# An encoder layer's mix stage: step sizes by column groups, decay rows by way of device memory, and a later last query copy

## What was changed

The step-size products are turned round: `wdt` is stationary (32 columns), `hT` moves (256 columns), and the eight row blocks go to four groups of 32 PSUM partitions. ScalarE copies the four partial sums to SBUF, and after the first `z` unit two products with a matrix of four stacked identities add them up and transpose them. The running sums are written with four products instead of six, their transposes are float32 instead of three bfloat16 parts. The transposed sums (32 rows of 256) are stored to device memory, and eight transfers on the SyncE queue each read four rows back to all 128 partitions, in two SBUF buffers that take turns; `seg` on TensorE is gone, and `seg_mask` reads SBUF. Scores of head 0 start when three of the five key and query copies are in; the transposes of the last query pair come after the first gate unit, their copy after the first exponentials. The attention branch's first unit waits for the last head's output ahead of its eighth product instead of ahead of its first. The diff, cut:

```diff
...
+        acs_d = nc.dram_tensor("acs_rows", [32, SEQ], F32, kind="Internal").ap()
         bank = [ctx.enter_context(nc.psum_tensor(f"bank{i}", [P, 512], F32)) for i in range(8)]
...
         nacs = sb("nacs", [P, TT, 32])
-        acsT = sb("acsT", [96, SEQ], BF16)
+        acsT = sb("acsT", [32, SEQ])
         prm = sb("prm", [P, P])
         dske = sb("dske", [8, P])
-        acsP = sb("acsP", [P, TT, 3, 32], BF16, at=place_of["prm"])
-        acsR = sb("acsR", [P, TT, 32], at=place_of["dske"])
-        sel = sb("sel", [96, 32], BF16)
-        identb = sb("identb", [P, P], BF16)
+        sel = sb("sel", [P, 32])
         mix_only = sb("mix_only", [P, UNIT], at=place_of["cst"] + 4 * C_GE)
...
         ropeb = arena[:, 3584:4096].rearrange("p (t n) -> p t n", t=TT)
+        dtp = arena[:, 7168:7424]
+        seg_even = arena[:, 8192:9216]
+        seg_first = over[:, 2560:3584]
+        seg_odd = over[:, 9216:10240]
         xp = arena[:, 8192:9232].rearrange("p (b m l) -> p b m l", b=2, m=2)
...
+        def seg_rows(g):
+            if g == 1:
+                return seg_first
+            return seg_odd if g % 2 else seg_even
...
         w1v = w_mlp1[0].rearrange("e (a p j) n -> e a p (j n)", p=P, j=2)
...
             sp.dma_start(arena[0:4, 0:256], g_ffn[0].rearrange("(a c) -> a c", a=4)).then_inc(row_in, 16)
+            def load_seg(g):
+                sp.dma_start(seg_rows(g), acs_d[4 * g:4 * g + 4, :].rearrange("r l -> (r l)").partition_broadcast(P)).then_inc(seg_in[g % 2], 16)
...
             for n in range(N_MIX):
...
                 sp.dma_start(k_view(mix_slot(n)), mix_src(n)).then_inc(slot_full[mix_slot(n)], 16)
+                if n == U_Q + 1 + RING_MIX:
+                    sp.wait_ge(acs_stored, 16)
+                    load_seg(0)
+                    load_seg(1)
+                if U_G + RING_MIX <= n < U_G + RING_MIX + 6:
+                    g = n - U_G - RING_MIX + 2
+                    sp.wait_ge(seg_masked, 2 * g - 2)
+                    if g == 3:
+                        sp.wait_ge(roped_ready, 5)
+                    load_seg(g)
...
             def first_free(p):
...
                     sp.wait_ge(roped_ready, 5)
+                    sp.wait_ge(seg_masked, NH)
                     sp.wait_ge(yz_ready, 2 * KD)
...
-            def unit(n, rhs=None, tokens=None):
+            def unit(n, rhs=None, tokens=None, last_in=None):
...
                     for k in range(KD):
+                        if last_in is not None and a == 0 and k == KD - 1:
+                            last_in()
                         o = bank[n % 2][:, a * 256:(a + 1) * 256]
...
             pe.wait_ge(prm_taken, 2)
-            for t in range(TT):
-                for k in range(KD):
-                    last = nc.tensor.matmul(bank[6][:, t * 32:(t + 1) * 32], hT[:, k, t * P:(t + 1) * P], wdt[:, k, :],
-                                            start=(k == 0), stop=(k == KD - 1))
+            for k in range(KD):
+                j = k % 4
+                last = nc.tensor.matmul(bank[6][32 * j:32 * (j + 1), 0:SEQ], wdt[:, k, :], hT[:, k, :],
+                                        start=(k < 4), stop=(k >= 4), skip_group_check=True)
+            last.then_inc(dtp_psum, 1)
+            unit(U_Z, rhs=hT)
+            pe.wait_ge(dtp_ready, 1)
+            pe.wait_ge(sel_ready, 1)
+            for t in range(TT):
+                last = nc.tensor.matmul(bank[6][:, 256 + t * 32:256 + (t + 1) * 32], dtp[:, t * P:(t + 1) * P], sel[:, :],
+                                        start=True, stop=True)
             last.then_inc(dt_psum, 1)
-            for n in range(U_Z, U_K):
+            for n in range(U_Z + 1, U_K):
                 unit(n, rhs=hT)
...
             f, b_ = slice(0, NH), slice(NH, 2 * NH)
-            nc.tensor.matmul(bank[7][:, 0:16], m_le, dta[:, 0, f], start=True, stop=True)
-            nc.tensor.matmul(bank[7][:, 16:32], ones, dta[:, 1, b_], start=True, stop=False)
-            nc.tensor.matmul(bank[7][:, 16:32], m_ge, dta[:, 0, b_], start=False, stop=True)
-            nc.tensor.matmul(bank[7][:, 32:48], ones, dta[:, 0, f], start=True, stop=False)
-            nc.tensor.matmul(bank[7][:, 32:48], m_le, dta[:, 1, f], start=False, stop=True)
-            nc.tensor.matmul(bank[7][:, 48:64], m_ge, dta[:, 1, b_], start=True, stop=True).then_inc(acs_psum, 1)
+            sums = bank[7][:, 0:64].rearrange("p (d t h) -> p d t h", d=2, t=TT)
+            nc.tensor.matmul(sums[:, 0], m_le, dta[:, :, f], start=True, stop=False, skip_group_check=True)
+            nc.tensor.matmul(sums[:, 1], m_ge, dta[:, :, b_], start=False, stop=False, skip_group_check=True)
+            nc.tensor.matmul(sums[:, 0, 1, :], ones, dta[:, 0, f], start=False, stop=True, skip_group_check=True)
+            nc.tensor.matmul(sums[:, 1, 0, :], ones, dta[:, 1, b_], start=False, stop=True, skip_group_check=True).then_inc(acs_psum, 1)
             unit(U_Q, tokens=hT)
-            pe.wait_ge(sel_ready, 1)
-            pe.wait_ge(acsP_ready, 1)
-            for t in range(TT):
-                last = nc.tensor.matmul(bank[7][0:96, 256 + t * P:256 + (t + 1) * P],
-                                        acsP[:, t, :, :].rearrange("p a c -> p (a c)"), identb[:, :], start=True, stop=True)
+            pe.wait_ge(acsN_ready, 2)
+            for t in range(TT):
+                last = nc.tensor.transpose(bank[7][0:32, 256 + t * P:256 + (t + 1) * P], acsN[:, t, :], ident)
             last.then_inc(acsT_psum, 1)
...
             unit(U_V, tokens=hT)
-            qk_transposes(4)
...
-            def seg(g):
...
-                for hh in range(2):
-                    h = 2 * g + hh
-                    if h >= 2:
-                        pe.wait_ge(seg_masked, h - 1)
-                    for d in range(2):
-                        r = d * NH + h
-                        last = nc.tensor.matmul(bank[2 + hh][:, d * 256:(d + 1) * 256],
-                                                sel[:, r:r + 1].to_broadcast([96, P]), acsT[:, :],
-                                                start=True, stop=True)
-                    last.then_inc(seg_psum, 1)
...
-            pe.wait_ge(qT_ready, 5)
-            pe.wait_ge(acsT_ready, 1)
-            seg(0)
+            pe.wait_ge(qT_ready, 3)
             scores(0)
...
                 unit(U_G + g, rhs=hT)
+                if g == 0:
+                    qk_transposes(4)
...
                 if g < 7:
-                    seg(g + 1)
+                    if g + 1 in (4, 6):
+                        pe.wait_ge(qT_ready, 4 + (g + 1) // 6)
                     scores(g + 1)
...
-            pe.wait_ge(o_ready, 8)
-            unit(U_BA, rhs=qT)
+            pe.wait_ge(o_ready, 7)
+            unit(U_BA, rhs=qT, last_in=lambda: pe.wait_ge(o_ready, 8))
             pe.wait_ge(ysq_added, 8)
...
             silu(5)
+            act.wait_ge(dtp_psum, 1)
+            nc.scalar.activation(dtp, bank[6][:, 0:SEQ], ACT.Copy).then_inc(dtp_ready, 1)
             for u in range(4):
...
             act.wait_ge(acsT_psum, 1)
-            nc.scalar.activation(acsT[:, :], bank[7][0:96, 256:512], ACT.Copy).then_inc(acsT_ready, 1)
+            nc.scalar.activation(acsT[:, :], bank[7][0:32, 256:512], ACT.Copy).then_inc(acsT_ready, 1)
+            act.wait_ge(acsT_ready, 1)
+            act.dma_start(acs_d[:, :], acsT[:, :]).then_inc(acs_stored, 16)
             for v in range(2, 5):
...
             nc.scalar.activation(vN[:, :, :], bank[U_V % 2][:, :].rearrange("p (t c) -> p t c", t=TT), ACT.Copy).then_inc(unit_taken, 1)
-            qT_copy(4)
...
             seg_exps(0)
+            qT_copy(4)
             for g in range(8):
...
                                        ALU.mult, ALU.mult).then_inc(hT_ready, 1)
-            V.tensor_copy(identb[:, :], ident)
-            link(V.tensor_tensor(sel[:, :], cst[0:96, C_ID:C_ID + 32], cst[0:96, C_ID + 32:C_ID + 64], ALU.add))
-            V.tensor_tensor(sel[:, :], sel[:, :], cst[0:96, C_ID + 64:C_ID + 96], ALU.add).then_inc(sel_ready, 1)
+            V.tensor_reduce(sel[:, :], ident.rearrange("p (j c) -> p c j", j=4), AXX, ALU.add).then_inc(sel_ready, 1)
...
             dve.wait_ge(vec_in, 16 * 7)
-            link(V.tensor_tensor(dtv[:, :, :], bank[6][:, 0:64].rearrange("p (t c) -> p t c", t=TT),
+            link(V.tensor_tensor(dtv[:, :, :], bank[6][:, 256:320].rearrange("p (t c) -> p t c", t=TT),
                                  dtb_b.unsqueeze(1).to_broadcast([P, TT, 32]), ALU.add))
...
             dve.wait_ge(acs_psum, 1)
-            V.tensor_copy(acsN[:, :, :], bank[7][:, 0:64].rearrange("p (t c) -> p t c", t=TT)).then_inc(acsN_ready, 1)
-            V.tensor_scalar(nacs[:, :, :], bank[7][:, 0:64].rearrange("p (t c) -> p t c", t=TT), -1.0, None, ALU.mult).then_inc(acsN_ready, 1)
-            dve.wait_ge(acsN_ready, 2)
-            link(V.tensor_copy(acsP[:, :, 0, :], acsN[:, :, :]))
```

(18 more changed lines are left out.)

## The computation

```python
def token_mixer(h, ...):
    proj = h @ w_in
    z, xbc, dt_f, dt_b, q, k, v, gates = jnp.split(proj, SPLITS, axis=-1)
    ...
    dtf = jax.nn.softplus((dt_f + dt_bias_f).astype(jnp.float32))
    ...
    y = (y_f + y_b + xs * d_skip[:, None]).reshape(b, s, SSM_INNER)
    ...
    br_attn = blocked_attention(q, k, v) @ w_br_attn
    g_s, g_a = jnp.split(jax.nn.sigmoid(gates), N_BRANCHES, axis=-1)
    return (g_s * br_ssm + g_a * br_attn) @ w_out

def ssd_scan(x, dt, A, Bm, Cm):
    ...
    a_cs = jnp.cumsum(a, axis=2)
    seg = a_cs[:, :, :, None] - a_cs[:, :, None, :]
    lmat = jnp.exp(jnp.where(mask, seg, -jnp.inf))
    y_diag = jnp.einsum('bclsgh,bcsghp->bclghp', cb[..., None] * lmat, xr)
    ...
def reference(x, ...):
    x = x + token_mixer(rmsnorm(x, g_mix[l]), ...)
    x = x + moe_ffn(rmsnorm(x, g_ffn[l]), ...)
    return rmsnorm(x, g_final)
```

## Baseline

| | before |
|---|---|
| median of 3 runs | 1238.97 us (1237.17 to 1240.93) |
| the profiled execution's own time / its span | 1240.11 us / 1238.3 us |
| busy over the span: TensorE / VectorE / ScalarE | 1166.6 / 361.1 / 181.5 us |
| 60 to 120 us: TensorE busy, VectorE busy, DMA share | 60.00 us, 18.54 us, 0.43 |
| 120 to 180 us: TensorE busy, VectorE busy, DMA share | 60.00 us, 46.60 us, 0.34 |
| GB/s in slices 9, 10 and 11 of 40 (31 us each) | 272, 349, 426 |
| chain that ended last | TensorE 58%, DMA 39% |

### Its profile

One profiled execution on the slowest core, in us unless ns is written; L12 is line 12 of the kernel. 1 busy time (PEld: TensorE's weight loads), 2 busy tenths in 40 slices (PEclk: granted clock), 3 DMA queues, 4 the chain that ended last, 5 costly groups with the idle time before them and its releaser, 6 DMA issues.

```text
span 1238.3 us, 17071 instructions
## 1 busy us (share of the span) xinstructions
PE 1166.6 (94%) x6739; PEld 584.4 (47%) x6739; DVE 361.1 (29%) x1019; ACT 181.5 (15%) x373; POOL 21.0 (2%) x34
## 2 busy tenths in 40 slices
PE   9999999999999999999989989999999999999996
PEld 7888888888533334333333333333333333333332
DVE  4506788221522223222222222222222222222212
ACT  2122344100311011110000000111110110101102
POOL 0001101000000000000000000000000000000000
PEclk9999999999999999999999999999999999999999
DMA  9943333446999999999999999999999999999995
GB/s 312 314 136 109 130 102 102 173 167 272 349 426 426 427 429 425 428 427 428 429 429 427 429 428 429 427 429 429 428 429 427 430 430 427 429 427 429 429 424 218
DMA packets 69702, 444.74 MB, mean 359 GB/s; under 512 B 6264, under 2 KB 43612, under 8 KB 44285
## 3 DMA queue, kind: packets, MB, share of 16 engines
q1 hardware_dynamic: 66552, 442.52, 87.1%
q10 hardware_dynamic: 3109, 1.64, 0.5%
HBM read 443.10 MB, written 1.05 MB: 359 GB/s over the span
## 4 chain that ended last, share of the span: by engine, by line
PE 58%; DMA 39%; ACT 1%; DVE 1%; issue 1%; ACTq 0%; SPq 0%; POOL 0%; DVEq 0%
DMA ring<-in_w_mlp_dram 38%; PE bank L785 27%; PE bank L534 14%; PE bank L537 4%; PE bank L780 3%; PE bank L767 2%; PE bank L836 1%; ACT arena L1159 1%; PE bank L666 1%; PE bank L656 1%; PE bank L510 1%; PE bank L628 1%; PE bank L696 1%; PE bank L774 1%; DMA prm<-in_conv_w_dram 0%
## 5 line engine op out<-in xcount | busy, mean ns | idle before, releaser
L785 PE MATMUL bank<-ring,arena 128*64 128x512 f32 x3040 | 681.7, 597 | 51.6 <-DMA ring<-in_w_mlp_dram 49.6
L785 PEld LDWEIGHTS bank<-ring,arena 128*64 128x64 f32 x3040 | 206.8, 137 | 474.9 <-issue 365.4
L1537 DVE TENSOR_TENSOR arena<-bank,b1T 128x256 f32<-128x256 f32 x128 | 53.9, 421 | 588.2 <-PE bank L836 585.1
L534 PE MATMUL bank<-hT,ring 128*128 128x256 f32 x544 | 121.1, 383 | 0.0
L534 PEld LDWEIGHTS bank<-hT,ring 128*128 128x128 f32 x544 | 104.4, 192 | 14.5
L1156 ACT ACTIVATE arena<-bank 128x512 f32<-128x512 f32 x32 | 19.1, 597 | 443.1 <-PE bank L785 443.1
L780 PE MATMUL bank<-arena 64*128 64x512 f32 x256 | 63.6, 615 | 0.8 <-ACT arena L1168 0.8
L537 PE MATMUL bank<-ring,hT 128*128 128x256 f32 x288 | 63.8, 380 | 0.0
L537 PEld LDWEIGHTS bank<-ring,hT 128*128 128x128 f32 x288 | 54.2, 190 | 7.1
L767 PEld LDWEIGHTS bank<-slotP,hb 128*128 128x128 bf16 x1488 | 45.2, 98 | 22.9 <-issue 22.7
L767 PE MATMUL bank<-slotP,hb 128*128 128x64 bf16 x1488 | 48.8, 193 | 0.0
(11 more groups left out here) (237 smaller groups left out, 652.6 us busy)
## 6 DMA issues: line engine op xcount, KB each, us to landing
ring<-in_w_mlp_dram SPq DMA_DIRECT2D x186, 2048.0 KB, 32.6
ring<-in_w_in_dram SPq DMA_DIRECT2D x24, 1024.0 KB, 10.8
ring<-in_w_mlp_dram SPq DMA_DIRECT2D x8, 1024.0 KB, 21.2
ring<-in_w_br_attn_dram SPq DMA_DIRECT2D x4, 1024.0 KB, 5.0
ring<-in_w_br_ssm_dram SPq DMA_DIRECT2D x4, 1024.0 KB, 5.0
ring<-in_w_out_dram SPq DMA_DIRECT2D x4, 1024.0 KB, 5.1
xres<-in_x_dram SPq DMA_DIRECT2D x2, 512.0 KB, 4.5
mix_only<-in_w_mlp_dram SPq DMA_DIRECT2D x1, 1024.0 KB, 7.1
```

The lines of the kernel that those rows point to most:

```text
L534: last = nc.tensor.matmul(o, w[:, k, a * P:(a + 1) * P], rhs[:, k, :], start=(k == 0), stop=(k == KD - 1))
L785: return nc.tensor.matmul(bank[b][side * CAP:(side + 1) * CAP, :], tokens, w, start=start, stop=stop, skip_group_check=True)
L1537: step(V.tensor_tensor(o, side(bank[b][:, :]), bias_h.to_broadcast([P, 4, CAP]), ALU.add))
```

## On the chip

Faster: a run takes 0.61% less time than it did.

The changed kernel takes 1230.52 us, median of 5 runs (1230.16 to 1232.46), beside 1239.37 us for the kernel before in the same session: ratio 0.9939, 95% interval 0.9927 to 0.9950, so 0.6% faster. The profiled execution took 1230.72 us with a span of 1228.8 us. Busy times are 1158.3 us on TensorE, 360.6 us on VectorE and 181.6 us on ScalarE.

The account below looks back on a forecast made before the run. TensorE was taken to pace the mix stage, weight transfers the expert stage. Savings of 2.2, 3.5, 0.9, 0.6 and 0.45 us, less 0.1, sum to 7.6 us: 1231.3 us, range 1228.5 to 1235.5.

Parts of the forecast that it names:

- What bounds the kernel: TensorE paces the mix stage, weight transfers the expert stage; a shorter TensorE chain moves the 908 us behind it forward.
- The step sizes: Mix stage: step-size products go from 3.49 us to 0.9 plus 0.44 us as column groups overlap, saving 2.2 us.
- The broadcasts: Mix stage: eight decay broadcasts leave TensorE, 0.60 us each less a 0.16 us tail, 3.5 us together.
- The waits: Mix stage: TensorE's wait for the last query copy, 0.9 us, and most ahead of the attention branch, 0.6 us, go.
- The small terms: Mix stage: two fewer products for the sums give 0.45 us; float32 transposes take back 0.1 us.
- The forecast's way to a slower end: Mix stage: broadcast transfers land some 2 us late in six groups, 12 us wait, about 1243 us; slower 0.05.
- the little reserve that was forecast: Mix stage: VectorE waits 0.98 us for each settled group's broadcast, so stands a group shorter by 0.44 us, little spare.

Follow-up runs that it names:

- the second set of timed runs: The changed kernel, unaltered, timed again beside the kernel before: 1229.90 us (4 runs) beside 1237.66 us, ratio 0.9933.

## Looking back

### Why the prediction was right, and where its sizes were off

The forecast was 1231.3 us, faster, and 1230.52 us was measured.

What bounds the kernel: the forecast said that TensorE sets the pace of the mix stage, the weight transfers that of the expert stage, and that a shorter TensorE chain moves the whole expert stage forward. This held. From the first step-size product to the first expert's first product TensorE took 262.38 us before and 254.60 us after, and the expert stage from there to its last product 909.03 and 908.95 us. The experts' weight loads, which those products release, were issued just as much earlier as the first expert began. The 7.78 us less on TensorE are the main cause of the gain: 7.78 of 1239 us is a ratio of 0.9937, and two sets of timed runs gave 0.9939 and 0.9933.

The step sizes: the forecast took 3.49 us before, 0.9 + 0.44 us after, 2.2 us saved, on the ground that products in different column groups overlap. The rows show 1.00 + 0.36 us, 2.13 us saved, of which 0.10 us is lost again in the weight products around them, now cut in two. The two new parts were each taken some 0.1 us wrong, in opposite directions. With all eight products put into one group they took 3.57 us, and the kernel 1234.3 us. The Trainium skill, "TensorEngine Tiling (Array Packing)", Tiling Modes, says that tiles work independently and can run their products in parallel. The runs agree: 3.57 against 1.00 us for the same eight products, a factor of 3.6 from four groups.

The broadcasts: forecast 3.5 us for eight sets of four products. With just these put back, as work nobody waits for, the stretch grew by 3.51 us and a turn of the loop went from 10.29 to 10.73 us. In the two first traces their eight sets come to 3.52 us.

The waits: forecast 0.9 us at the first head and 0.6 us at the attention branch. From the kernel before to the changed one, less the broadcasts, the rows give 0.94 and 0.74 us, so the second was taken somewhat too small. With the old order of the last query copy and the attention branch put back alone, the stretch grew by 1.89 us, 1.14 at the first head and 0.74 at the branch. The idle time itself was 0.69 and 0.47 us both times. The rest is the pipeline that drains and fills around a wait and, in that run, 0.2 us more in the first turn of the loop.

The small terms: two products fewer gave 0.45 us as forecast (1.36 to 0.91 us), and the float32 transposes took back 0.09 us. One weight unit, that ahead of the running sums' transposes, became 0.17 us shorter, which the forecast didn't name and no run explains. Together the rows make 2.03 + 3.52 + 0.94 + 0.74 + 0.45 - 0.09 + 0.17, which with 0.02 of rounding and small differences are the 7.78 us. That the forecast's 7.6 comes so close is in part luck: its step sizes were 0.17 us too large, its waits 0.18 us too small.

What could have taken it back did not. The forecast's way to a slower end was decay rows that land some 2 us late. In the loop they landed 1.6 to 3.8 us ahead of their use, and VectorE never waited for them: the margin is there but small. VectorE had the little reserve that was forecast: 9.69 us for a turn of TensorE's 10.29.

The forecast of 7.6 us against 8.85 us of difference between the medians: the rows give 7.78 us, the interval of the ratio reaches from 6.2 to 9.0 us, and the second set of timed runs gave 7.8 us. The spans of the two first traces differ by 9.5 us, and 2.14 us had come about before the first changed product; 0.5 us were lost again behind the last product of the experts. In the kernel before, TensorE's granted clock was 0.50, that is 1.2 GHz, at 42 to 44 us, and in the changed kernel's first trace it was not; in its second trace it was, at 12 to 14 us. The stretch of products in which the fall lies took 15.61 us with it and 14.02 us without, 1.6 us. Ahead of the fall at 42 us TensorE had done 2 us of sixteen small transposes, but the same transposes stand in the traces without it. The Trainium skill, "TensorE: Matmul & The Clock Gate", Part 1, says of a kernel's start that the window of the clock gate is free-running and that the same kernel therefore has more or fewer slow products from run to run. The two traces of the changed kernel, with a fall at 12 us and with none, fit that, though both falls seen here come later than a kernel's first products.

Whether the change has a share in the place of the fall is not settled. All three traces with the old order of the last query copy and the attention branch (the kernel before twice, and the changed kernel with that order alone put back) have the fall at 42 us, and none of the four with the new order has it there. But the start of the kernel divides the same seven traces. The two with a fall at 12 us are those in which TensorE waited longest for a small load at about 8 us, 1.34 and 1.50 us, against 0.64 us at most in the others. Of the five others, the three with the fall at 42 us reached the sixteen transposes at 38.02 to 38.40 us, and the two without a fall at 37.83 and 37.85 us. No run tells these two readings apart.

### What to carry to other kernels

Before a change in an early stage is priced, look for what happens at the seam to the next one: here the later stage ran at the transfers' pace for 909 us, yet every microsecond saved ahead of it came through, because its transfers are released by the earlier stage's products, and their issue moved with these. Compare two single traces from the first changed place on: here 2.14 us of their difference lay ahead of it. Where an engine has no idle time, count start to start in its timeline, take each small group that leaves the chain at that price, and add the drained pipeline (0.25 and 0.27 us here) to every wait that goes. Here a product with few output columns became cheap by moving 256 columns past narrow weights because neighbours in the order went to different column groups (1.00 us for eight); put into one group they cost what they replaced (3.57 us).

### What the runs showed of the hardware

A whole program that starts with the same products can meet a fall of TensorE's clock at different places: 0.50 at 42 to 44 us in three traces, at 12 to 14 us in two, and nowhere before 1220 us in two more. Each of these falls cost 1.6 to 1.7 us in the rows. When two single traces of kernels are compared, the clock of the stretches ahead of the change has to be read first; here it would have lent the change 1.6 us more than it brought.

Transfers of 512 KB that spread the same 4 KB of device memory to 128 partitions took 6.2 and 6.5 us to landing (medians), longer than the 5.0 us of the 1 MB weight loads. Seven of the eight were issued right behind such a load in the same queue, and no run separates the wait in the queue from the spreading.
